# A channel phase whose small work on PE stands behind whole groups of 24 dense products

## The chip, the cores and the metric

One Trainium2 chip, and one core of it. The metric is device time in microseconds (us) of one launch; the median of three runs of the kernel before is 2696.9 us (2691.5 to 2698.01). A kernel has five engines that run their own instruction streams in order and meet only at semaphores: PE (matrix products), DVE (vector), ACT (scalar functions), POOL (general) and SP, which here issues every DMA.

## The reference, cut to what matters

One decoder layer on a prompt of 2048 tokens and on 8 sequences of 4 sampled tokens. A single input projection feeds three groups of heads: A, a sliding-window attention, B, a Mamba-2 state-space mixer, and C, a dilated sliding-window attention. Their outputs are joined, projected and added, and a squared-ReLU MLP follows.

```
proj = rmsnorm(h) @ w_in                       # columns for A, C, z, xbc, dt
oa   = banded_attention(qa, ka, va, 128, sink)
oc   = combine(dilated attention, dilations 1, 4, 16)
xbc  = silu(causal_dwconv(xbc))                # B: depthwise convolution of width 4
y    = ssd_chunked(x, dt, A, B, C)             # B: scan in chunks of 128 tokens
ob   = rms_normalize(y * silu(z)) * g
h    = h + concat(oa, ob, oc) @ w_out
h    = h + square(relu(rmsnorm(h) @ w_up)) @ w_down
```

Every float32 product of matrices is made of three float16 products: each factor is split into a high and a low half, and high*high, high*low and low*high are added.

## The kernel before, in words

The kernel has two stages. `tokens` computes the projection columns of A and C. `core`, which starts some 330 us into the span, has a **channel phase**, and then output projection and MLP in four blocks of 512 tokens. The change is in the channel phase.

The channel phase computes the columns of B, transposed (channels on partitions): for each of four blocks `n` of 512 tokens there are twelve **groups** `i`. A group is eight slices of the contraction by three float16 products, so 24 dense products of 128x128 by 128x512 into one PSUM bank (`channels`, line 2207, products in line 2204). Groups 0 to 7 of a block are convolved; groups 8 to 11 are the columns of z and are not. A group is handed out as two **halves** of 12 products each: the plan yields the unit `("col", n, i, half)` twice. ACT takes the finished group out of PSUM only at the second half (`take_col`, lines 1543 and 1550), and DVE convolves it there (`conv`, line 1921, three taps, then a copy of the last three columns). After groups 0, 4 and 8 a `silu` unit follows on ACT (lines 1559 and 1560), with a load of its table before and another after it.

Between the halves the plan puts **slots** of other work, which use the six "spare" PSUM banks and belong to attention, to the scan of the sampled tokens, to the chunked scan and to the joining of the attention branches:

- `("att", first, end, k)`: slot k does one step of each of four tiles, in this order on PE: values of tile k-3 (`give_values`, line 2297), transposes of the probabilities of tile k-2 (`turn_p`, line 2309), scores of tile k-1 (`score`, line 2323), transposes of q and k of tile k (`turn_qk`, line 2335). On DVE the same slot copies the output of tile k-3 (lines 1830 and 1831), adds bias and takes the maximum of tile k-1 (lines 1847 and 1854), makes the low half of the probabilities of tile k-2 (line 1866, which the values of the **next** slot wait for), and the low half of q and k of tile k (line 1872, which the scores of the next slot wait for). On ACT it makes the high halves (lines 1626 and 1631) and the exponentials of tile k-1 (line 1638), which the transposes of the next slot wait for.
- `("sscan", part)`: seven parts of the sampled tokens' scan. Parts 0 and 3 to 6 have products on PE into banks that attention uses too (part 0: lines 2366 to 2378, part 1: 2388 and 2392, parts 3 to 6: 2402).
- `("scan", c, part)`: three parts for each chunk c of 128 tokens. On DVE part 0 ends in the mixing matrix (lines 1982 to 1995) that the products of part 1 on PE (line 2438) wait for, and part 2 is the normalisation (PE line 2452, DVE lines 2016 and 2019).
- `("weigh", t)` and `("turn", t)`: the join of the attention branches (PE line 2537).

Which slot stands where is laid down by hand in `plan` of `core`: `beside` maps the number of a half, 24n + 2i + half, to the slots due behind it. The first sixteen attention tiles advance by 1.5 halves for each slot, so they fall by turns behind a first half and a second half; the next ones advance by 2 halves; the scan parts by 2, 1 and 1. Every engine, SP too, runs through the same list of units in order, each taking its own share of a unit. A slot that waits on PE thus holds up the dense products that stand behind it.

The weights of a group come from DRAM through `ring`, five slots fetched ahead by SP; `load_qkv` fetches the q, k, v rows of a tile two slots ahead, three buffers in turn.

Of the kernel before, what the change touches and what calls it, by code (L numbers as in the profile page):

```python
# [649 lines left out]
def core(nc, io, before):  # L650

    with ExitStack() as ctx:
# [210 lines left out]
        def att_slots(first, end):  # L863
            return [("att", first, end, k) for k in range(first, end + 3)]

        def scan_parts(c):
            return [("scan", c, part, 0) for part in range(3)]

        def joins(b):
            out = []  # L870
            for t in range(4 * b, 4 * b + 4):
                out += [("weigh", t, 0, 0), ("turn", t, 0, 0)]
            return out

        def plan():

            beside = collections.defaultdict(list)
            at = 1.0
            for slot in att_slots(0, att_end[0]):
                beside[int(at)].append(slot)  # L880
                at += 1.5
            for slot in att_slots(att_end[0], att_end[1]):
                beside[int(at)].append(slot)
                at += 2
            for k in range(7):
                beside[15 + 2 * k].append(("sscan", k, 0, 0))
            for c in range(4):
                for part, gap in zip(scan_parts(c), (2, 1, 1)):
                    beside[int(at)].append(part)
                    at += gap  # L890
            for unit in joins(0):
                beside[int(at)].append(unit)
                at += 2 if unit[0] == "weigh" else 0
            for n in range(4):
                for i in range(12):
                    for half in range(2):
                        yield "col", n, i, half
                        if half and i % 4 == 0 and (n or i):
                            yield "silu", n if i else n - 1, i // 4 - 1 if i else 2, 0
                        if n == 0 and i in (3, 6) and half == 0:  # L900
                            yield "dt", i // 6, 0, 0
                        yield from beside.pop(24 * n + 2 * i + half, [])
            yield "silu", 3, 2, 0
            for n in sorted(beside):
                yield from beside[n]
            for i in range(KT):
                yield "out", 0, i, 0
            yield "sum", 0, 0, 0
            for b in range(NB):
                beside = iter(())  # L910
                if b + 1 < NB:
                    some = [[s] for s in att_slots(att_end[b + 1], att_end[b + 2])]
                    for c in range(4 * b + 4, 4 * b + 8):
                        x1, x2, x3 = scan_parts(c)
                        some += [[x1], [], [x2], [x3]]
                    j = joins(b + 1)
                    some += [[j[0]], [], [j[1], j[2]], [], [j[3], j[4]], [], [j[5], j[6]], [], [j[7]]]
                    some += [[]] * (56 - len(some))
                    if b == 1:
                        some[1] = some[1] + [("sq", 0, 0, 0)]  # L920
                        for k in range(16):
                            some[3 + 3 * k] = some[3 + 3 * k] + [("split", k, 0, 0)]
                            some[5 + 3 * k] = some[5 + 3 * k] + [("sk", k // 2, k % 2, 0)]
                    if b == 2:
                        for k in range(3):
                            some[2 * k] = some[2 * k] + [("sx", k, 0, 0)]
                        for k in range(16):
                            some[8 + 2 * k] = some[8 + 2 * k] + [("split", 16 + k, 0, 0)]
                            some[9 + 2 * k] = some[9 + 2 * k] + [("sv", k // 2, k % 2, 0)]
                        some[41] = some[41] + [("se", 0, 0, 0)]  # L930
                    beside = iter(some)
                for q in range(4):
                    for f in range(HF):
                        yield "up", b, HF * q + f, 0
                        yield from next(beside, [])
                    for i in range(KT):
                        yield "down", b, KT * q + i, 0
                        if q < 3:
                            yield from next(beside, [])
                            continue  # L940
                        if i >= 1:
                            yield "y", b, i - 1, 0
                        if i >= 2 and b + 1 < NB:
                            yield "out", b + 1, i - 2, 0
                assert not list(beside)
                if b + 1 < NB:
                    yield "out", b + 1, 6, 0
                    yield "y", b, 7, 0
                    yield "out", b + 1, 7, 0
                    yield "sum", b + 1, 0, 0  # L950
            yield "tail", NB - 1, 0, 0
            yield "y", NB - 1, 7, 0
            yield "tail", NB - 1, 1, 0

        units = list(plan())


# [1727 lines left out]
```

## Time and profile before

| | |
|---|---|
| median of 3 runs | 2696.9 us (2691.5 to 2698.01) |
| the profiled execution, its own time | 2695.12 us |
| its span in the trace | 2693.2 us |
| mean granted clock of TensorE | 0.962 |
| PE busy | 2476.5 us, 92% of the span |
| DVE, ACT, POOL busy | 44%, 31%, 10% of the span |
| channel phase in the trace | 340 to 787 us |

The profile is a recording of one execution. "Idle before <- releaser" on a row is how long the engine had stood still before that instruction and whose work ended it. The start of a row is in us from the start of the span. A product on PE overlaps the one before it, so a run of 12 dense products is written with 2.75 us, while the next work can start 2.6 us after its start; a run of 24 with 5.34 and 5.18. PEclk is the clock that TensorE was granted, as a share of full speed (1.0 is 2.4 GHz, 0.5 is 1.2 GHz).

### The profile page before, as it was taken

What the parts mean: (1) busy time and instruction counts of PE and PEld (TensorE: products, weight loads), DVE (VectorE), ACT (ScalarE), POOL (GpSimd) and SP (SyncE); (2) the same over time, 40 slices, a digit from 0 to 9 for tenths busy, and PEclk for the clock granted to TensorE, in tenths of its full rate; (3) what the DMA queues carried; (4) which work ended last, traced back from release to release, by engine and by line L of the source; (5) the groups of instructions that cost most, each with busy time, mean ns of one, the idle gap of its engine ahead of it and who ended that gap; (6) DMA issues with size and microseconds to landing.
All of it is one profiled execution on the core that took longest, in us unless ns stands there. A gap on an engine that the chain in (4) does not pass through costs nothing.

```text
span 2693.2 us, 43459 instructions
## 1 busy us (share of the span) xinstructions
PE 2476.5 (92%) x17747; PEld 1459.6 (54%) x17747; DVE 1194.0 (44%) x2780; ACT 843.8 (31%) x1528; POOL 278.5 (10%) x306
## 2 busy tenths in 40 slices
PE   7799679798878999999899999897999999899999
PEld 4355336354434555544455554443655446688887
DVE  4245345466634767752354564105556620322222
ACT  4332244265343543431243331114342211301110
POOL 0011213011101211000111110011201000000000
PEclk9899888899999999999999999998999999999999
DMA  6335373455554566776434465433445544222222
GB/s 220 120 115 183 135 236 127 161 188 165 171 185 158 197 199 212 252 235 211 127 110 138 146 175 155 152 125 96 156 154 169 163 150 124 79 95 95 95 95 85
DMA packets 342822, 414.33 MB, mean 154 GB/s; under 512 B 60704, under 2 KB 271520, under 8 KB 342369
## 3 DMA queue, kind: packets, MB, share of 16 engines
q1 hardware_dynamic: 342624, 411.55, 47.5%
q8 instruction: 142, 2.33, 0.4%
q14 instruction: 56, 0.45, 0.1%
HBM read 304.19 MB, written 107.30 MB: 153 GB/s over the span
## 4 chain that ended last, share of the span: by engine, by line
PE 71%; DVE 6%; ACT 3%; issue 3%; DMA 2%; SPq 2%; POOL 0%; POOLq 0%; DVEq 0%; ACTq 0%
PE core_dense L2204 60%; PE core_spare L2309 2%; PE core_spare L2323 1%; PE core_dense L2229 1%; PE core_spare L2335 1%; PE core_spare L2297 1%; PE core_spare L2458 1%; DVE core_col L1921 1%; DMA core_js<-scratch_sums 1%; DVE core_h L1815 1%; DMA core_ring<-scratch_kept_w 1%; DVE core_r L1792 1%; PE core_spare L2438 1%; DVE core_p L1847 0%; ACT core_p L1638 0%
## 5 line engine op out<-in xcount | busy, mean ns | idle before, releaser
L2204 PE MATMUL core_dense<-core_u,core_ring 128*128 128x512 f16 (+2 forms) x4800 | 884.1, 344 | 26.2 <-DVE core_u L1788 17.7
L2204 PEld LDWEIGHTS core_dense<-core_u,core_ring 128*128 128x128 f16 x4800 | 472.0, 99 | 404.0 <-issue 46.2
L2204 PE MATMUL core_dense<-core_r_hi,core_ring 128*128 128x512 f16 (+2 forms) x2560 | 651.4, 340 | 2.5 <-DVE core_h L1815 2.5
L2204 PE MATMUL core_dense<-core_r_lo,core_ring 128*128 128x512 f16 (+2 forms) x1280 | 435.4, 340 | 0.0
L2204 PEld LDWEIGHTS core_dense<-core_r_hi,core_ring 128*128 128x128 f16 x2560 | 251.0, 98 | 198.6 <-issue 7.6
L2204 PE MATMUL core_dense<-core_pu,core_ring 128*128 128x512 f16 x1152 | 272.2, 394 | 30.1 <-DMA core_pu<-scratch_u 22.5
L1815 DVE SCALAR_TENSOR_TENSOR core_h<-core_dense,core_h 128x512 f32<-128x512 f32 (+2 forms) x160 | 94.3, 590 | 424.9 <-PE core_dense L2204 424.6
L1603 ACT ACTIVATE core_r<-core_dense 128x512 f32<-128x512 f32 (+2 forms) x160 | 82.4, 515 | 545.4 <-PE core_dense L2204 545.3
L1803 DVE TENSOR_TENSOR core_r<-core_r 128x512 f32<-128x512 f32 (+2 forms) x160 | 96.9, 605 | 335.4 <-ACT core_r L1603 334.9
L2204 PEld LDWEIGHTS core_dense<-core_pu,core_ring 128*128 128x128 f16 x1152 | 115.6, 101 | 166.7 <-issue 27.7
L564 PE MATMUL tok_prod<-tok_w_hi,tok_u 128*128 128x512 f16 (+1 forms) x768 | 203.4, 355 | 0.0
L2204 PEld LDWEIGHTS core_dense<-core_r_lo,core_ring 128*128 128x128 f16 x1280 | 125.5, 98 | 93.7 <-issue 1.3
L1779 DVE SCALAR_TENSOR_TENSOR core_ring<-core_staged,core_ring 128x1024 f16<-128x1024 f32 x72 | 90.1, 1253 | 127.6 <-ACT core_ring L1530 126.5
L564 PE MATMUL tok_prod<-tok_w_lo,tok_u 128*128 128x512 f16 (+1 forms) x384 | 135.9, 354 | 0.0
L1638 ACT ACTIVATE core_p<-core_p,core_neg 128x256 f32<-128x256 f32 (+1 forms) x256 | 99.7, 461 | 92.0 <-DVE core_neg L1854 91.4
L1471 POOL TENSOR_TENSOR core_v_hi<-core_qkv,core_ones 128x256 f16<-128x256 f32 (+1 forms) x82 | 62.9, 767 | 524.7 <-DMA core_qkv<-out_tok 273.5
L1921 DVE SCALAR_TENSOR_TENSOR core_col<-core_conv_raw,core_cw,core_col 128x512 f32<-128x512 f32 x96 | 75.5, 786 | 92.6 <-ACT core_conv_raw L1550 90.3
L1507 POOL TENSOR_TENSOR core_ssum<-core_ssum,core_r 128x512 f32<-128x512 f32 (+1 forms) x28 | 35.9, 1283 | 743.6 <-ACT core_r L1583 743.6
L564 PEld LDWEIGHTS tok_prod<-tok_w_hi,tok_u 128*128 128x128 f16 x768 | 75.9, 101 | 67.0 <-issue 7.1
L1806 DVE TENSOR_TENSOR core_r_lo<-core_r,core_r_hi 128x512 f16<-128x512 f32 (+2 forms) x160 | 99.2, 620 | 17.0 <-DVE core_r L1803 0.5
L1847 DVE CUSTOM_DVE_ANT_0 core_p<-core_spare,core_bias 128x256 f32<-128x256 f32 (+1 forms) x256 | 81.2, 372 | 31.4 <-PE core_spare L2323 28.9
L1573 ACT ACTIVATE core_h<-core_dense 128x512 f32<-128x512 f32 (+2 forms) x40 | 20.7, 517 | 221.6 <-PE core_dense L2204 217.2
(299 smaller groups left out, 2736.8 us busy)
## 6 DMA issues: line engine op xcount, KB each, us to landing
core_ring<-scratch_kept_w SPq DMA_DIRECT2D x264, 512.0 KB, 4.3
scratch_kept_w<-core_ring SPq DMA_DIRECT2D x72, 512.0 KB, 5.6
core_qkv<-out_tok SPq DMA_DIRECT2D x48, 384.0 KB, 5.7
core_staged<-in_w_up SPq DMA_DIRECT2D x32, 512.0 KB, 4.7
core_staged<-in_w_down SPq DMA_DIRECT2D x32, 512.0 KB, 5.1
out_tok<-tok_tok SPq DMA_DIRECT2D x16, 644.0 KB, 3.0
core_piece<-in_c_kt SPq DMA_DIRECT2D x32, 288.0 KB, 4.0
core_piece<-in_c_v SPq DMA_DIRECT2D x16, 576.0 KB, 4.5
```

What stands on the lines that cost most here:

```text
L564: last = pe.matmul(bank[0:nt, 0:w], l, r[:, k, c0:c0 + w], start=k == 0 and i == 0, stop=k == KT - 1 and i == 2, skip_group_check=True)
L1471: pool.tensor_tensor(hi, v, ones[:, 0:w].rearrange("p (h d) -> p h d", d=HD), ALU.mult).then_inc(vh_ready, 1)
L1603: act.activation(r[:, n % 2, 0:w], bank_of["up", b, f, q][:, 0:w], ACT.Relu, scale=1.0 / (WS * HS)).then_inc(r_ready, 1)
L1638: last = act.activation(p[:, hh, cols], p[:, hh, cols], ACT.Exp, bias=neg[:, hh:hh + 1])
L1779: dve.scalar_tensor_tensor(ring[:, q % R, :, 1, :], w_raw[n % RW], WS, ring[:, q % R, :, 0, :], ALU.mult, ALU.subtract).then_inc(lo_split, 1)
L1803: dve.tensor_tensor(r2[:, n % 2, 0:w], r[:, n % 2, 0:w], r[:, n % 2, 0:w], ALU.mult).then_inc(r2_ready, 1)
L1806: dve.tensor_tensor(r_lo[:, f % HF, off:off + w], r2[:, n % 2, 0:w], r_hi[:, f % HF, off:off + w], ALU.subtract).then_inc(rl_ready, 1)
L1815: dve.scalar_tensor_tensor(here, bank_of["down", b, i, q][:, 0:w], HS * HS / WS, here, ALU.mult, ALU.add).then_inc(down_added, 1)
L1847: last = dve.tensor_tensor_reduce(p[:, hh, cols], spare[1 + bank][:, :].rearrange("p (a c) -> p a c", c=2 * P)[:, at, cols], bias[:, BIAS_ ...
L1921: dve.scalar_tensor_tensor(dst, conv_raw[:, i, j:j + 512], cw[:, i, j:j + 1], dst, ALU.mult, ALU.add).then_inc(tap, 1)
L2204: ins = pe.matmul(bank, w[:, k, part, :], s, start=first and j == 0, stop=last and j == 2, skip_group_check=True)
L2309: last = pe.transpose(spare[3 + b][:, at:at + P], p[:, 2 * b + hh, half * P:(half + 1) * P], ident[:, :])
```

## The change

Slots are no longer taken out of `beside` behind each half. Behind a second half, the slots due behind the first half and those due behind the second are taken, in this order. Nothing is added to or removed from the list: the 689 units are the same.

```diff
                         if n == 0 and i in (3, 6) and half == 0:
                             yield "dt", i // 6, 0, 0
-                        yield from beside.pop(24 * n + 2 * i + half, [])
+                        if half:
+                            yield from beside.pop(24 * n + 2 * i, []) + beside.pop(24 * n + 2 * i + 1, [])
             yield "silu", 3, 2, 0
```

Fourteen slots move one half later: the attention slots 1, 2, 5, 6, 9, 10, 13, 14, 17 and 18 of the first sixteen tiles, and part 2 of the scan of chunks 0 to 3. The units around the places where two slots now stand together, before on the left and after on the right (`col 0,5,1` is the second half of group 5 of block 0; nothing is quoted where the order is the same):

```
before                                       after
col 0,2,0  att 2  col 0,2,1  att 3           col 0,2,0  col 0,2,1  att 2  att 3
col 0,5,0  att 6  col 0,5,1  att 7           col 0,5,0  col 0,5,1  att 6  att 7
col 0,7,0  att 9  col 0,7,1  sscan 0         col 0,7,0  col 0,7,1  att 9  sscan 0
col 0,8,0  att 10 col 0,8,1  silu            col 0,8,0  col 0,8,1  silu
           att 11 sscan 1                               att 10 att 11 sscan 1
col 0,10,0 att 13 col 0,10,1 sscan 3         col 0,10,0 col 0,10,1 att 13 sscan 3
col 0,11,0 att 14 col 0,11,1 att 15 sscan 4  col 0,11,0 col 0,11,1 att 14 att 15 sscan 4
col 1,1,0  att 17 col 1,1,1  sscan 6         col 1,1,0  col 1,1,1  att 17 sscan 6
col 2,7,0  scan 0,2 col 2,7,1  scan 1,0      col 2,7,0  col 2,7,1  scan 0,2 scan 1,0
col 2,9,0  scan 1,2 col 2,9,1  scan 2,0      col 2,9,0  col 2,9,1  scan 1,2 scan 2,0
col 2,11,0 scan 2,2 col 2,11,1 scan 3,0      col 2,11,0 col 2,11,1 scan 2,2 scan 3,0
```

Slots 1, 5 and 17 move alone from behind the first half to behind the second half of their group, slot 18 to the place where the first slot of the next sixteen-row chain (`att 16,28,16`) stands, and part 2 of chunk 3 to the place of `weigh 0`, which has no work on PE. The `dt` units stay behind their first halves.

## Rows read from the trace of the kernel before

**Rows 1.** The page: the chain that ended last, share of the span by engine
```profile
PE 71%; DVE 6%; ACT 3%; issue 3%; DMA 2%; SPq 2%; POOL 0%; POOLq 0%; DVEq 0%; ACTq 0%
```

**Rows 2.** Waits of PE, 339 to 787 us: total us, times, longest us
```profile
PE core_spare L2335 <- DMA core_qkv<-out_tok: 12.8, 1, 12.8
...
PE core_dense L2204 <- DMA core_ring<-scratch_kept_w: 7.5, 1, 7.5
PE core_spare L2297 <- DVE core_p_lo L1866: 5.4, 2, 3.7
...
PE core_spare L2323 <- DVE core_qk_t L1872: 1.5, 1, 1.5
PE core_spare L2309 <- DVE core_dec L1938: 0.9, 1, 0.9
```

**Rows 3.** Timeline of PE, slot 5 (start us, us, instructions)
```profile
387.15 0.19 PE L2297 MATMUL core_spare<-core_v_hi,core_p_hi 128*128 128x65 f16 x1 [3.69 <-DVE core_p_lo L1866]
...
390.27 5.92 PE L2204 MATMUL core_dense<-core_pu,core_ring 128*128 128x512 f16 x24
```

**Rows 4.** Timeline of PE, slots 8 and 9
```profile
410.24 0.19 PE L2297 MATMUL core_spare<-core_v_hi,core_p_hi 128*128 128x65 f16 x1
...
412.10 2.75 PE L2204 MATMUL core_dense<-core_pu,core_ring 128*128 128x512 f16 x12
416.58 0.19 PE L2297 MATMUL core_spare<-core_v_hi,core_p_hi 128*128 128x65 f16 x1 [1.73 <-DVE core_p_lo L1866]
...
418.71 2.75 PE L2204 MATMUL core_dense<-core_pu,core_ring 128*128 128x512 f16 x12
```

**Rows 5.** Timeline of DVE in the same stretch
```profile
411.59 2.60 DVE L1921 SCALAR_TENSOR_TENSOR core_col<-core_conv_raw,core_cw,core_col 128x512 f32<-128x512 f32 x3 [1.26 <-ACT core_conv_raw L1550]
...
415.73 0.75 DVE L1866 TENSOR_TENSOR core_p_lo<-core_spare,core_p_hi 128x256 f16<-128x256 f32 x2
416.40 0.68 DVE L1872 TENSOR_TENSOR core_qk_t<-core_spare,core_qk_t 128x512 f16<-128x512 f32 x1
```

**Rows 6.** Timeline of ACT around the silu behind group 8, block 0
```profile
432.47 0.60 ACT L1550 ACTIVATE core_col<-core_dense 128x512 f32<-128x512 f32 x1 [0.45 <-PE core_dense L2204]
...
437.61 0.66 ACT L1626 ACTIVATE core_p_hi<-core_spare 128x256 f16<-128x256 f32 x2
...
438.62 1.28 ACT L1638 ACTIVATE core_p<-core_p,core_neg 128x128 f32<-128x128 f32 x4
```

**Rows 7.** Timeline of PE, slot 15 behind group 11, block 0
```profile
474.37 0.19 PE L2297 MATMUL core_spare<-core_v_hi,core_p_hi 128*128 128x65 f16 x1
...
478.60 2.21 PE L2402 MATMUL core_spare<-core_grown,core_b_tok 32*128 32x256 f32 x8 [2.19 <-DVE core_qk_t L1872]
```

**Rows 8.** Timeline of DVE in slot 15
```profile
477.00 0.74 DVE L1866 TENSOR_TENSOR core_p_lo<-core_spare,core_p_hi 128x256 f16<-128x256 f32 x2
```

**Rows 9.** Timeline of PE, chunks 1 and 2 of the scan
```profile
674.90 2.75 PE L2204 MATMUL core_dense<-core_pu,core_ring 128*128 128x512 f16 x12
677.49 1.05 PE L2452 MATMUL core_spare<-core_m,core_ones 128*128 128x128 f32 x8
...
682.07 5.34 PE L2204 MATMUL core_dense<-core_pu,core_ring 128*128 128x512 f16 x24
689.56 0.45 PE L2438 MATMUL core_spare<-core_dec,core_xdt 128*64 128x128 f32 x4 [2.15 <-issue]
```

**Rows 10.** Timeline of DVE there
```profile
681.98 0.68 DVE L1982 TENSOR_TENSOR core_xdt<-core_spare,core_small 128x512 f32<-128x512 f32 x1
```

**Rows 11.** Windows (us, busy and count of PE, PEld, DVE, ACT, POOL, clock, DMA, GB/s)
```profile
434.20:439.20 5.00, 5.00 (x73) 4.76 (x72) 1.92 (x10) 4.96 (x8) 0.00 (x0) 1.00 0.40 147
439.20:447.80 8.60, 8.60 (x74) 8.28 (x73) 0.28 (x1) 0.70 (x3) 0.00 (x0) 0.50 0.61 207
387.10:390.30 3.20, 3.06 (x33) 2.38 (x34) 1.65 (x8) 1.37 (x5) 0.81 (x2) 0.64 0.96 352
```

**Rows 12.** Timeline of the SP queue ahead of slot `att 16,28,16`
```profile
517.74 1.71 SPq L1195 DMA_DIRECT2D core_qkv<-out_tok  x3
```

## The prediction

> **What bounds the kernel now.** I read the page's chain first: 71% of the span is PE [rows 1], so time is lost where PE stands still or runs slowly. The change touches only the channel phase, so I read PE's waits there next. Two of them are DMAs, for the second weight group (7.5 us) and for the q, k, v rows of the next chain of tiles (12.8 us). The others come from a slot that reached PE before DVE or ACT had finished what the slot before it had asked for: 5.4 us in two waits for the low half of the probabilities, 1.5 us for q and k, 0.9 us for the sampled scan [rows 2]. Then I followed one such wait in the timeline.
>
> The pattern is slots 8 and 9 [rows 4]. Group 6 ends at 410.24, and slot 8 takes PE until 412.10, so 1.86 us for a slot that waits for nothing. A half of 12 products follows (2.59 us of cover). Slot 9 may start its values only at 416.58, 1.73 us late, because ACT and DVE first deal with the group that has just ended: the convolution's taps fill DVE from 411.59 to 414.19, and only after the output copies and the maxima does the low half of the probabilities come out at 416.48, and the low half of q and k at 417.08 [rows 5]. So **6.34 us after a convolved group's end** the next slot can begin, whatever PE does meanwhile, and at 6.84 us the bank of q and k is free.
>
> **The change, part by part.** No instruction is added or removed; only cover moves. A half less of it stands between some slots, and a half more between others.
>
> *Cover gained.* Slots 5 and 9 now come behind a whole group (5.18 us), so PE gets to them 1.86 + 5.18 = 7.04 us after the group before ended, later than 6.34. Slot 5's wait of 3.69 us goes, and with it the slow stretch behind it: the slot took 3.12 us instead of 1.86, and the group after it 5.92 instead of 5.34 [rows 3, 9], so 1.84. Slot 5's wait is longer than slot 9's because DVE also has the steps of `dt` there, queued behind the convolution of group 2 and slot 3; after the change that convolution is over sooner, before slot 3, so I count the `dt` steps as done in time. From slot 8's end to slot 9's end took 6.61 us [rows 4] against 2.59 + 1.86: 2.2 back. Slot 10's 0.9 goes [rows 2]. Slot 1's 1.5 brings nothing: PE then waits for weights that arrive when they did. In all **-8.6 us**.
>
> *Cover lost.* Each pair stands behind one group. The second slot waits until 6.34 us after that group's end and then takes 2.13 us (416.58 to 418.71), so the pair ends at 8.47 us, against 3.72 for two slots that wait for nothing: +4.75.
> - Slots 2 and 3: +4.7 (slot 2 has no values yet, which shortens both sides).
> - Slots 6 and 7: +4.75, and some 0.2 more, as the silu behind group 4 now also makes slot 6 wait: **+5.0**.
> - Slots 10 and 11: no convolution here, but ACT must first do the silu with its two table loads. ACT begins to take group 8 at 432.47, starts the high halves at 437.61 and ends the exponentials at 439.90 (438.62 + 1.28), so 5.1 and 7.4 us after its start, and some 0.2 more after the group's end [rows 6]. The transposes of slot 11 wait for the latter, and the pair ends at some 9.1: **+5.3**.
> - Slots 14 and 15: neither convolution nor silu. Slot 15's own rows show the bare chain: low half at 477.74, 3.37 us after the group's end at 474.37 [rows 7, 8]. The pair ends at 5.5: **+1.8**.
> - Part 0 of the sampled scan behind slot 9 needs the q-k bank, free 6.84 us after the group's end; slot 9 ends at 1.86: **+5.0**. Part 3 behind slot 13 waits as part 4 does today behind slot 15, 2.19 us [rows 7]: **+2.2**.
>
> Together +24.0. Part 6 behind slot 17 and slot 18 ahead of the next chain need nothing that is late.
>
> *Scan.* With part 2 of a chunk directly ahead of part 0 of the next, DVE's normalisation stands ahead of the next mixing matrix. Today DVE begins chunk 2's part 0 at 681.98 [rows 10], 7.1 us after chunk 1's products ended at 674.90; it began 4.5 us after the normalisation's products at 677.49 [rows 9]. After the change that is 5.18 + 4.5 = 9.7 us, so 2.6 later; of this I take 2.2, since POOL's share, which DVE meets in the middle, then overlaps less. Chunk 1, whose convolution is in the way today already, I put at 1.3 (estimate, half of 2.6). The bounds are 0, if DVE's lag is not what part 1 waits for (its wait of 2.15 us is put down to "issue"), and 3 x 2.6. **+5.7.** Part 2 of chunk 3 feeds nothing before the join, whose rows come by DMA.
>
> *Clock.* Behind the 3.69 us wait the granted clock was 0.64 over slot 5's stretch, a mix of the two levels, and it cost the 1.84 us above; behind 1.73 us nothing is slow [rows 3, 4, 11]. The pairs 2-3, 6-7, 10-11, the sampled part 0 and the scan of chunks 2 and 3 (2.15 + 2.2) get waits of 4 to 5 us: 6 x 1.84 = 11.0. Part 1 of the sampled scan runs at 1.0 for 5.0 us and at 0.5 (1.2 GHz) for 8.6 us, with the same 73 products in each [rows 11]; if it starts at 0.5 behind the late slot 11, its first half costs 3.6 more. **+14.6.** Bounds: nothing, and the second rival. The Trainium skill ("TensorE: Matmul & The Clock Gate", Part 1) says that the ramp's penalty is under 1% of a typical span and should not be fitted. By it the sum would lose these 14.6 and give 2716. The row of slot 5 disagrees: 1.84 us for one wait, and here there are six.
>
> *The sum.* -8.6 + 24.0 + 5.7 + 14.6 = +35.7. The profiled execution took 2695.1 us, 1.8 under the median of the runs; 2695.1 + 35.7 = 2730.8, and I say **2730**. SP's own order hardly matters: weights are five groups ahead and q, k, v two slots.
>
> **The rivals.** *Swallowed.* The 12.8 us wait ahead of the next chain [rows 2] could take up delays from before it. Against it: the loads are issued at 517.74 [rows 12], and in the unit list SP comes to them only behind the stores of part 6 of the sampled scan, which PE's delay pushes along. If their arrival stayed where it is, of -8.6 + 24.0 + 4 x 1.84 + 3.6 = 26.4 only 13.6 would remain, and with the scan's 5.7 + 3.7 it is 2718.
>
> *The clock stays low longer.* If behind each of the six waits the slot (1.26) and half a group (2.59 more at half rate) are slow, 6 x 3.85 = 23 replaces 11, and the time is 2742. The Trainium skill's same page ("HAM oscillation") describes a PE that loses its clock at every one of a row of waits. The trace so far shows one full group that was only 0.58 us slower.
>
> *Not slower: the bare chain.* If, with a whole group to drain their queues, ACT and DVE served each pair as they serve slot 15, with the group's own evacuation and convolution out of the way, all four pairs would cost 1.8, both scan parts 2.2, and the chunked scan nothing: 7.2 + 4.4 - 8.6 = +3.0, so 2698, and no wait would be long enough to slow the clock. For it: slot 15's chain is that short [rows 7, 8]. Against it: the unit list puts the group's evacuation and taps ahead of the slots behind it, on both engines, at the very moment at which the pair starts [rows 5]. It decides where the low half appears: at 3.4 or at 6.3 us after the group's end. If moreover nothing were waited for at all, -8.6 would remain, 2686.
>
> That the change does nothing can be left out, as the order of 14 slots differs.
>
> **How the numbers follow.** Forecast 0.68; swallowed 0.10; clock low for longer 0.10; not slower 0.12, of it 0.04 for a time under 2687. A measurement of this kernel can tell about 0.3%, 8 us, from no change; so faster 0.04, same 0.08, slower 0.88. For the range: without any clock term 2716, without the scan term too 2711, and "swallowed" with the low end of the scan about 2709; at the top 2742, and 4 more if the scan takes 3 x 2.6 with it. 2709 to 2746.
>
> **What would show it.** Right: slots 3, 7 and 11 with PE idle 4 to 5 us before line 2297, released by the low half of the probabilities; the sampled part 0 idle 5 us for the q-k bank; slots 5 and 9 without a wait; line 2438 some 4.4 us late twice; the granted clock of the phase below today's; the end of the phase (787 us) some 35 us later, and everything behind it merely shifted. Wrong: waits of 1.5 us or less at these slots; the wait for the q, k, v rows much shorter than 12.8; or a changed length of the stretch behind the channel phase.

## The result and the profile after

The changed kernel takes **2728.1 us** (median of 4 runs, 2725.2 to 2731.4), against 2696.9 for the one before (2691.5 to 2698.0, 4 runs). The ratio is 1.0125, with a 95% interval of 1.0107 to 1.0142: 31 us slower by the medians, 34 by the ratio. The profiled executions, 2730.1 and 2695.1 us, differ by 35.0. The line numbers of after are one higher from line 902 on.

The page of after shows the same kind of chain as [rows 1], with PE at its head and hardly changed shares:

```profile
PE 72%; DVE 6%; ACT 4%; issue 2%; SPq 2%; DMA 1%; POOL 0%; POOLq 0%; DVEq 0%; ACTq 0%
```

Where the time went is read from windows with the same work in both. A window begins where the one before it ends, each time with the first dense product of a stage: of the channel phase, of group 2, of the group behind `att 16,28,16`, of the one behind part 0 of chunk 0's scan, of the ones behind part 1 of chunk 3 and behind `turn 3`, and the end. Windows of before (us, busy and count of PE, PEld, DVE, ACT, POOL, clock, DMA, GB/s):

```profile
339.99:362.88 22.89, 13.86 (x69) 6.30 (x70) 7.18 (x19) 4.89 (x10) 3.45 (x6) 0.87 0.82 250
362.88:525.23 162.35, 136.23 (x1029) 81.43 (x1030) 82.64 (x301) 67.38 (x151) 30.33 (x41) 0.87 0.50 168
525.23:630.32 105.09, 103.00 (x883) 58.21 (x882) 62.99 (x206) 60.43 (x116) 15.69 (x23) 0.99 0.55 176
630.32:710.00 79.68, 64.90 (x407) 39.74 (x403) 50.44 (x109) 35.68 (x46) 14.93 (x11) 0.91 0.51 156
710.00:754.83 44.83, 31.49 (x146) 15.12 (x145) 31.91 (x100) 16.67 (x25) 1.27 (x1) 0.94 0.64 189
754.83:2693.23 1938.40, 1847.18 (x13546) 1103.29 (x13544) 821.64 (x1846) 549.77 (x968) 164.32 (x172) 0.98 0.47 149
```

The same windows of after:

```profile
340.22:363.33 23.11, 14.08 (x68) 6.37 (x69) 7.10 (x19) 4.78 (x10) 3.46 (x6) 0.80 0.83 262
363.33:557.19 193.86, 151.37 (x1030) 91.92 (x1031) 83.76 (x301) 67.48 (x151) 29.55 (x41) 0.77 0.41 140
557.19:662.06 104.87, 102.79 (x883) 58.08 (x881) 62.98 (x206) 60.44 (x116) 15.70 (x23) 0.99 0.53 177
662.06:750.16 88.10, 69.09 (x406) 42.79 (x403) 49.74 (x112) 36.96 (x47) 14.91 (x12) 0.89 0.47 148
750.16:793.61 43.45, 33.47 (x146) 15.60 (x144) 30.37 (x94) 15.38 (x24) 0.71 (x1) 0.88 0.57 173
793.61:2728.19 1934.58, 1843.67 (x13547) 1102.38 (x13544) 823.24 (x1847) 549.73 (x968) 164.64 (x172) 0.98 0.46 149
```

The second window, the attention tiles and the sampled scan (the **front** from here on), is 31.5 us longer: PE stands still for 42.5 in place of 26.1 us (+16.4) and is busy for 15.1 us more with the same 1030 products, at a mean clock of 0.77 in place of 0.87. The chunked scan is 8.4 us longer (+4.2 idle, +4.2 busy). The joins are 1.4 us shorter, and the last window is 3.8 us shorter, where PE's busy time is 3.5 less with the same products; the order there is the same.

Waits of PE, 339 to 830 us, after (total us, times, longest):

```profile
...
PE core_spare L2439 <- DVE core_dec L1996: 18.4, 4, 5.4
PE core_spare L2336 <- DMA core_qkv<-out_tok: 12.9, 1, 12.9
PE core_spare L2538 <- DVE core_jt L2053: 10.0, 4, 5.0
PE core_spare L2298 <- DVE core_p_lo L1867: 9.4, 2, 5.0
...
PE core_spare L2298 <- issue: 6.3, 3, 4.6
PE core_spare L2367 <- DVE core_qk_t L1873: 4.8, 1, 4.8
PE core_spare L2403 <- DVE core_qk_t L1873: 4.4, 2, 2.2
```

The wait for the q, k, v rows is as long as in [rows 2]. SP issues those loads 32.1 us later than in [rows 12], as its timeline of after shows:

```profile
549.80 1.69 SPq L1196 DMA_DIRECT2D core_qkv<-out_tok  x3
```

The places one by one, timeline of PE after. The first five are slot 3, slot 7, part 0 of the sampled scan behind slot 9, slot 11 and part 3 behind slot 13; then come slot 15 and, in the chunked scan, part 1 of chunk 2:

```profile
376.95 0.21 PE L2298 MATMUL core_spare<-core_v_hi,core_p_hi 128*128 128x65 f16 x1 [4.34 <-DVE core_p_lo L1867]
...
408.43 0.22 PE L2298 MATMUL core_spare<-core_v_hi,core_p_hi 128*128 128x65 f16 x1 [5.02 <-DVE core_p_lo L1867]
...
432.68 1.01 PE L2367 MATMUL core_spare<-core_ident,core_xbc 128*32 128x128 f32 x4 [4.83 <-DVE core_qk_t L1873]
...
452.45 0.22 PE L2298 MATMUL core_spare<-core_v_hi,core_p_hi 128*128 128x65 f16 x1 [4.58 <-issue]
...
491.99 1.96 PE L2403 MATMUL core_spare<-core_dec,core_b_tok 32*128 32x256 f32 x8 [2.20 <-DVE core_qk_t L1873]
...
505.13 0.19 PE L2298 MATMUL core_spare<-core_v_hi,core_p_hi 128*128 128x65 f16 x1 [1.45 <-issue]
...
723.60 0.70 PE L2439 MATMUL core_spare<-core_dec,core_xdt 128*64 128x128 f32 x4 [3.80 <-DVE core_dec L1996]
```

No values of slot 5 or 9 wait any more. Two windows of after show the clock, the first over group 8, the second over part 1 of the sampled scan:

```profile
438.00:446.00 8.00, 8.00 (x31) 3.12 (x31) 2.11 (x10) 0.80 (x2) 2.20 (x4) 0.66 0.00 0
...
456.40:473.60 17.20, 17.20 (x146) 16.55 (x146) 1.49 (x6) 1.76 (x5) 0.00 (x0) 0.50 0.19 70
```

Group 8 takes 7.9 us until the next slot, where the group before it takes 5.2. Part 1 takes 17.2 us at 0.50 from its start, where [rows 11] shows 5.0 us at 1.00 and 8.6 at 0.50: 3.6 us more.

### The profile page after: what moved, and what is told of

Same layout as the page of the kernel before. It is cut to its first block, busy times and chain, and to the rows that moved or that the text cites. A ratio compares the mean times of both kernels' runs of the same rounds, so it can differ in the third digit from the quotient of the medians.

```text
span 2728.2 us, 43459 instructions
## 1 busy us (share of the span) xinstructions
PE 2494.9 (91%) x17747; PEld 1473.0 (54%) x17747; DVE 1194.4 (44%) x2780; ACT 843.7 (31%) x1528; POOL 277.6 (10%) x306
## 4 chain that ended last, share of the span: by engine, by line
PE 72%; DVE 6%; ACT 4%; issue 2%; SPq 2%; DMA 1%; POOL 0%; POOLq 0%; DVEq 0%; ACTq 0%
PE core_dense L2205 60%; PE core_spare L2310 2%; PE core_spare L2324 1%; PE core_dense L2230 1%; PE core_spare L2336 1%; PE core_spare L2298 1%; PE core_spare L2459 1%; DVE core_col L1922 1%; DVE core_h L1816 1%; PE core_spare L2439 1%; DMA core_ring<-scratch_kept_w 1%; DVE core_p L1848 1%; PE core_spare L2393 1%; DVE core_r L1793 1%; PE core_spare L2440 0%
## 5 line engine op out<-in xcount | busy, mean ns | idle before, releaser
L2205 PE MATMUL core_dense<-core_pu,core_ring 128*128 128x512 f16 x1152 | 276.8, 401 | 31.3 <-DMA core_pu<-scratch_u 22.2
L1606 ACT ACTIVATE core_r_hi<-core_r 128x512 f16<-128x512 f32 (+2 forms) x160 | 88.0, 550 | 5.1
```

What stands on the lines that cost most here:

```text
L1606: act.activation(r_hi[:, f % HF, off:off + w], r[:, n % 2, 0:w], ACT.Square).then_inc(rh_ready, 1)
L2205: ins = pe.matmul(bank, w[:, k, part, :], s, start=first and j == 0, stop=last and j == 2, skip_group_check=True)
```

## The experiments

**One stage at a time.** `front_only` has the new order in blocks 0 and 1, `scan_only` in blocks 2 and 3.

```diff
-                        if half:
+                        if n >= 2:
+                            yield from beside.pop(24 * n + 2 * i + half, [])
+                        elif half:
                             yield from beside.pop(24 * n + 2 * i, []) + beside.pop(24 * n + 2 * i + 1, [])
```

(`scan_only` has `n < 2` there.)

> Only the channel blocks 0 and 1 (the attention tiles and the scan of the sampled tokens) have the new order; blocks 2 and 3 (the chunked scan) have the old one. The delays add up in place (forecast): the trace of the changed kernel is 31.9 us later than the one of before at the first slot of the next chain of tiles, and nothing behind takes that up, so 2696.9 + 31.9 = 2729 us (2726 to 2732). Rival, the later stages swallow part of it: the changed kernel gave back 5.3 us between the joins and 920 us, and if that were slack which any delay uses up, this kernel would come out near 2724. Two rows decide: the wait for the q, k, v rows (12.8 us in both kernels) and the waits of the joins.

> Only blocks 2 and 3 have the new order: part 2 of a chunk stands directly ahead of part 0 of the next. The forecast had 5.7 us of waits and 3.7 of clock for it; the trace of the changed kernel shows 8.2 us from 630 us to the end of chunk 3's products, and then 1.5 less in the joins. If the parts are independent, 2696.9 + 6.7 = 2703.6 us (2700 to 2706). Rival: the joins give more of it back when the front is undelayed (their waits were 12.9 us before and 10.0 after), so that 2699 or less is left, not to be told from no change.

Measured: 2721.9 us (2719.9 to 2725.4) and 2701.1 (2696.3 to 2703.9), the kernel before in these runs 2695.9; ratios 1.010 (1.0085 to 1.0115) and 1.002 (1.0011 to 1.003). By the medians the stages cost 26.0 and 5.3 us, together 31.3, and the change costs 31.2: they add up. But the 2721.9 us of `front_only` is 7 us under the expectation and nearer its rival's 2724. In its trace the front is as long as in the changed kernel (194.0 us), and the rows' wait is 13.0, so nothing is swallowed there. The joins' waits, the other row that was to decide, are 8.8 us in place of 12.9, and with them the stretch from the front's end to the end of the joins is 2.0 us shorter than in the kernel before: so much of the rival is right. The last window is 5.3 us shorter, 4.1 of it in PE's busy time, although its work is the same. In `scan_only` the joins' waits are 10.0 as in the change, so its rival, that more is given back there, did not come true.

The trace of `scan_only` shows how far a single profile can mislead. Its front has the order of before, yet the window of the front reads:

```profile
362.30:529.24 166.94, 140.69 (x1029) 85.07 (x1030) 83.06 (x301) 67.33 (x151) 30.59 (x41) 0.84 0.48 163
```

Idle time is 26.25 us, as before (26.12); busy time is 4.5 us longer, at 0.84 in place of 0.87. The same instructions in the same order get a different clock from one execution to the next. The Trainium skill ("TensorE: Matmul & The Clock Gate", Part 1) says of the start of a kernel that the number of products that run at the low clock varies from run to run. Here the trace shows the like in the middle of a kernel, 4.5 us of busy time. So of the 15.1 us of busy time above, some 4.5 may be owed to the one execution of before that was profiled.

**The order on ACT and DVE.** In `slots_first` PE and SP keep the changed order; ACT and DVE take the attention slots of the first chain ahead of the evacuation, the taps and the silu of the group that has just ended.

```diff
+        def held_back():
+            held = []
+            for u in units:
+                if u[0] == "att" and u[1] == 0:
+                    yield u
+                    continue
+                if u[0] != "silu":
+                    yield from held
+                    held = []
+                if u[0] == "silu" or u[0] == "col" and u[3]:
+                    held.append(u)
+                else:
+                    yield u
+            yield from held
...
-                for kind, b, i, k in units:
+                for kind, b, i, k in taking:
```

> The changed kernel, PE's and SP's order as it is, but ACT and DVE take the attention slots of the first sixteen tiles ahead of the evacuation, the convolution and the silu of the group that has just ended. Forecast's theory (the taps and the silu in front make the second slot of a pair late, 6.3 us behind the group's end): the chain shrinks to that of slot 15, 3.4 us, so slots 3, 7 and 11 wait some 1.5 us in place of 4.3 to 5.0, each pair costs 1.8, the sampled scan's part 0 waits 2 in place of 4.8, and the clock stays up: 4 x 1.8 + 2.0 + 2.2 - 8.6 = 2.8 for the front in place of 31.9, so 2728 - 29 = 2699 us (2697 to 2706). Rival, the pair itself is the cost (two slots' own work behind one group, whatever stands ahead of it on DVE and ACT): the waits stay at 4 to 5 us and the time near 2728. In between: if only the attention waits shrink and the sampled scan's stay with the clock falling behind it, 2712.

Measured: 2717.2 us (2711.3 to 2721.2), ratio 1.0079 (1.0063 to 1.0094). Measured against the kernel before, that is 10 us better than the change by the medians and 12 by the ratios, not 29. Waits of PE, 339 to 560 us:

```profile
PE core_spare L2316 <- DVE core_p_lo L1885: 6.1, 2, 4.7
...
PE core_spare L2316 <- issue: 2.9, 2, 1.4
PE core_spare L2385 <- DVE core_qk_t L1891: 2.1, 1, 2.1
```

The slots behaved as forecast where taps or silu alone had been in the way: slot 3 waits 1.49 us (4.34 in the change), slot 11 waits 1.45 (4.58 in the change, where the view names no releaser; that ACT's work for group 8 is behind it is shown here), part 0 of the sampled scan 2.1 (4.83). The 4.7 us is slot 7, and my edit made it: the silu of group 4, held back behind slot 5, now falls ahead of slot 6's high halves on ACT:

```profile
398.76 1.28 ACT L1578 ACT_TABLE_LOAD   x1
400.06 1.91 ACT L1578 ACTIVATE core_col<-core_col 128x2048 f32<-128x2048 f32 x1
401.98 1.28 ACT L1579 ACT_TABLE_LOAD   x1
403.28 0.66 ACT L1645 ACTIVATE core_p_hi<-core_spare 128x256 f16<-128x256 f32 x2
```

So what stands ahead of the pair on ACT and DVE is what makes it late; a pair with nothing ahead of it still waits some 1.5 us. But the clock came back only in part with the waits: in the front PE is busy for 145.7 us, against 151.4 in the change and 136.2 before. The stretch of slot 9, part 0 and group 8 has one wait of 2.1 us, and group 8 still takes 7.38 us, at 0.72:

```profile
364.65:541.21 176.56, 145.74 (x1030) 87.86 (x1031) 82.45 (x301) 67.20 (x151) 29.85 (x41) 0.82 0.45 153
...
432.87:440.25 7.38, 7.38 (x31) 3.02 (x31) 2.64 (x13) 0.80 (x2) 2.20 (x4) 0.72 0.00 0
```

The front is 17.3 us shorter than the change's, but this execution as a whole only 8.9 us; of the rest, 4.7 us lie in the last window, whose work and order are the same.

**Filling the waits.** `filled` puts 12 dense products, `fill_whole` 24, between the two slots of four places. The products belong to the next group, which begins anew behind the place, so their result is thrown away.

```diff
+                            due = beside.pop(24 * n + 2 * i, []) + beside.pop(24 * n + 2 * i + 1, [])
+                            for u in due:
+                                if n == 0 and i in (2, 5, 7, 8) and u == due[1]:
+                                    yield "fill", n, i + 1, 0
+                                yield u
...
-                    if kind == "col":
+                    if kind in ("col", "fill"):
                         channels(b, i, k)
```

> The changed kernel, with 12 dense products more on PE between the two slots of the pairs 2-3, 6-7, 10-11 and between slot 9 and the sampled scan's part 0: the first half of the next group, whose result is thrown away, since the group begins anew behind the pair. It adds 4 x 2.6 = 10.4 us of work on PE and takes nothing away. Forecast's theory of the clock (it falls behind idle stretches of 4 to 5 us, and that is the 15 us by which PE's busy time in the front exceeds that of before): the products lie in the waits of 4.3 to 5.0 us, the rest of each wait is 2.4 us or less, the clock stays up, and the time falls by some 11 us to 2717 (2713 to 2722), with the slots' starts where they were in relation to their group's end. Rival, the low clock has nothing to do with these waits, or lasts whatever PE does: the products change nothing or cost their own time, 2728 to 2738.

Measured: 2729.8 us (2725.9 to 2732.5), ratio 1.0127 (1.0112 to 1.0142): no gain. The windows of the front and of group 8:

```profile
362.17:555.76 193.59, 161.20 (x1077) 95.15 (x1078) 83.39 (x301) 67.31 (x151) 29.83 (x41) 0.81 0.41 140
...
435.26:442.44 7.18, 7.18 (x31) 2.95 (x31) 2.11 (x10) 0.80 (x2) 2.20 (x4) 0.74 0.01 2
```

Idle time fell by 10.1 us (42.5 to 32.4), so the 10.4 us of products did lie in the waits, none of which is over 2.3 at these places. But without them PE's busy time is 150.8, as in the change (151.4), and group 8 is slow here too (7.18 us, at 0.74). The forecast had read the low clock as the price of waits of 4 to 5 us; here it comes without them.

> The changed kernel, with a whole group's 24 dense products, thrown away, between the two slots of the pairs 2-3, 6-7, 10-11 and between slot 9 and the sampled scan's part 0 (the next group, which then begins anew). The kernel with only 12 there showed waits of 2.3 us or less and the clock low all the same, so the forecast's reading, that the clock falls behind idle stretches of 4 to 5 us, does not hold. New theory: it falls where dense products are thin over a longer stretch, small products and idle time alike. Then 24 of them between the slots keep it up: each place costs the 5.2 us of the products less the 4.3 to 5.0 us of its wait, 4 x 0.5 = 2 us in all, and gives back the slow time around the four places, which the trace of the changed kernel puts at some 12 us (groups 3, 6, 8 longer by 0.9, 0.5, 2.7; slots 3, 7 and part 0 by 1.2, 0.9, 1.7; the first half of part 1 by 3.6): 2728 - 10 = 2718 us (2714 to 2722). Rival, the clock in this stretch has another cause than what stands between the slots: 2729 to 2735.

> The kernel with 24 thrown-away products in four places once more, for its six times lie apart (2714.8 and 2717.8, the profiled one, against 2725.4 to 2731.3). In that profile PE's busy time from group 2 to the next chain's first group, without the 20.7 us of added products, was 137.5 us, about that of before (136.2), against 151.4 in the changed kernel; its waits were 23.6 against 42.5. If the clock in this stretch can go either way in the same order of instructions, a second profile near the upper times has the same waits and a busy time some 10 us longer. If it is at the lower times again, the busy time is that of the first. Should the waits differ, it is not the clock.

Measured: 2727.1 us (2714.8 to 2731.3, six runs) and, for the same kernel once more, 2723.2 (2721.2 to 2726.8); ratios 1.0111 (1.0092 to 1.013) and 1.0117 (1.01 to 1.0135). The expected 2718 us was missed. The fronts of the two profiled executions, of 2717.8 and 2721.2 us; under the second stands its group 8 (timeline of PE):

```profile
359.73:541.56 181.83, 158.24 (x1126) 93.01 (x1126) 83.85 (x301) 67.51 (x151) 29.94 (x41) 0.87 0.43 149
```

```profile
359.53:541.66 182.13, 158.33 (x1125) 93.08 (x1126) 84.00 (x301) 67.52 (x151) 29.91 (x41) 0.87 0.43 149
...
427.86 5.35 PE L2210 MATMUL core_dense<-core_pu,core_ring 128*128 128x512 f16 x24
```

Without the 96 added products (20.7 us) PE is busy for 137.5 us, as in the kernel before, and the front is 12 us shorter than the change's. With a whole group between the slots, then, the clock of these places stayed up, twice. The ratios fell by only 0.0014 and 0.0008 against the change's, 2 to 4 us, though, which lies within the intervals, and both profiles are of runs at the low end of their set. The mean granted clock that every run has on record differs: in the six runs it was 0.961 and 0.960 in the two under 2720 us and 0.955 to 0.958 in the four longer ones. So the longer executions had a lower clock; in which stretch, no trace here shows.

**One place undone.** `undo_9` has slot 9 back between the halves of group 7.

```diff
-                        if half:
+                        if n == 0 and i == 7:
+                            yield from beside.pop(24 * n + 2 * i + half, [])
+                        elif half:
```

> The changed kernel with slot 9 back between the halves of group 7, so that the sampled scan's part 0 stands behind a half again. The forecast priced this place at 5.0 us of wait and 1.8 of clock, less 2.2 that slot 9 gained: 2728 - 4.6 = 2723.5 us. The trace of the changed kernel shows more hanging on it: 5.4 us up to group 8, 2.7 us by which group 8 is slow, and 3.6 us of part 1 of the sampled scan that runs slow from its start. If these come from the place too: 2728 - 11 = 2717 us (2714 to 2720). Between 2722 and 2725 the forecast's price is right and the slow group 8 has another cause.

Measured: 2725.7 us (2723.9 to 2726.6), ratio 1.0113 (1.0098 to 1.0128). The interval overlaps the change's (1.0107 to 1.0142), so the run times show no gain. In the profile the front is 4.2 us shorter than the change's 193.86, near the 4.6 that the forecast had for this place; the 11 us are not there. The wait of slot 9 is back, and group 8 is as fast as any (window of the front, and timeline of PE):

```profile
363.55:553.22 189.67, 149.47 (x1029) 90.75 (x1030) 83.61 (x301) 67.46 (x151) 29.96 (x41) 0.80 0.41 142
...
425.44 0.19 PE L2300 MATMUL core_spare<-core_v_hi,core_p_hi 128*128 128x65 f16 x1 [2.05 <-DVE core_p_lo L1869]
...
434.61 5.35 PE L2207 MATMUL core_dense<-core_pu,core_ring 128*128 128x512 f16 x24
```

But slot 11 waits 4.58 us as in the change, and part 1 runs at the low clock all the same; the group behind part 3 then takes 8.2 us in place of 6.9. So what the clock gave back at one place was in part lost again at another.

**A slot that gains cover.** `slot5_alone` is the kernel before with slot 5 alone moved to where the change has it.

```diff
-                beside[int(at)].append(slot)
+                beside[int(at) + (slot[3] == 5)].append(slot)
```

> The kernel before with one slot moved: slot 5 behind the second half of group 4, where the change puts it; slot 6 stays between the halves of group 5. The forecast counted 5.5 us of gain for this slot by itself: 2694 - 5.5 = 2688.5 us. Rival: the cover that slot 5 gains is taken from slot 6, which then stands one half behind a group with a convolution and a silu; slot 6 waits some 2 to 4 us (the silu's table loads keep ACT 4.5 us), and the time is 2691 to 2695, no gain that can be told.

Measured: 2693.1 us (2687.3 to 2700.3) against 2692.5, ratio 1.0007 (0.9996 to 1.0019): no gain. Slot 5's wait falls from 3.69 to 1.08 us, and slot 6 waits 2.63 in its place (timeline of PE, slots 5 and 6):

```profile
383.14 0.19 PE L2297 MATMUL core_spare<-core_v_hi,core_p_hi 128*128 128x65 f16 x1 [1.08 <-issue]
...
390.65 0.21 PE L2297 MATMUL core_spare<-core_v_hi,core_p_hi 128*128 128x65 f16 x1 [2.63 <-DVE core_p_lo L1866]
```

Cover given to one slot was taken from the next. In the change slot 6 moves on too, and the wait ends up in front of slot 7.

**Versions without a pair.** `before_taps` is the kernel before, with ACT and DVE taking a finished group behind an attention slot of the first chain, or a chunk's part 0, that follows it directly (as in `slots_first`, but the silu stays). `rows_ahead` is the kernel before with the next chain's first three tiles loaded as early as within a chain:

```diff
-                        while next_qkv < min(k + 3, i):
+                        while next_qkv < min(k + 3, i + RQ if b == 0 else i):
```

> The kernel before, PE's and SP's order as it is, but ACT and DVE take the evacuation and the taps of a finished group behind an attention slot of the first sixteen tiles, or a chunk's part 0, that stands directly behind that group; the silu stays. The forecast's reason for its gain and loss (the taps in front of a slot hold its low halves back by some 3 us), turned into a version without any pair: slot 5's wait of 3.7 us falls by 2 to 3 and its slow stretch of 1.8 goes, slot 9's 1.7 goes, and the waits of chunks 0 and 1 (5.3 and 5.1 us before line 2438) fall to the 2.2 us of chunks 2 and 3: 2696 - 2.4 - 1.8 - 1.7 - 6 = 2684 us (2680 to 2689). Rival, the taps only move: the group's evacuation comes later, the slots behind a first half then meet the taps, and the waits appear there: 2693 to 2700.

> The kernel before, with the q, k, v rows of the next chain's first three tiles loaded two slots ahead of it, as within a chain, in place of behind the stores of the sampled scan. Forecast: its wait of 12.8 us was issued late, behind those stores, and could therefore swallow nothing. If that is so, the wait goes almost wholly, and 1.4 us of slow clock behind it: 2696 - 13.5 = 2682 us (2679 to 2687). Rival, the rows are late for another reason (a queue, or the buffers of the tiles before), or PE meets another wait there: 2690 or more.

Measured: `before_taps` 2689.9 us (2684.4 to 2692.5) against 2693.4, ratio 0.9984 (0.9976 to 0.9993), a third of what was expected. In the scan the waits before part 1 fell as expected, to 8.8 us in four:

```profile
PE core_spare L2455 <- issue: 8.8, 4, 2.3
...
PE core_spare L2314 <- DVE core_p_lo L1883: 5.1, 2, 2.8
```

In the attention the rival was right: slot 9's wait is gone and slot 5's is 2.8, but slot 7 now waits 2.3, and the sum is 5.1 where it was 5.4 [rows 2]. Besides, part 0 of the sampled scan now waits where it had not (timeline of PE):

```profile
420.93 0.60 PE L2383 MATMUL core_spare<-core_ident,core_xbc 128*32 128x128 f32 x4 [1.50 <-DVE core_qk_t L1889]
```

`rows_ahead` gave 2682.1 us (2679.3 to 2684.4), ratio 0.9953 (0.9941 to 0.9965), as expected: the 12.8 us wait is gone, but a wait of 3.2 us for the exponentials now stands there.

`best` has both edits; `best_spaced` has besides three halves in place of two from a chunk's part 0 to its part 1 and from a weigh to its turn:

```diff
-                for part, gap in zip(scan_parts(c), (2, 1, 1)):
+                for part, gap in zip(scan_parts(c), (3, 1, 1)):
...
-                at += 2 if unit[0] == "weigh" else 0
+                at += 3 if unit[0] == "weigh" else 0
```

> The kernel before with two edits together that each came out faster than it: ACT and DVE take a finished group behind the slot that stands directly behind it, and the next chain's first rows are loaded ahead of the sampled scan's stores. They touch different waits (slots 5 and 9 and line 2438; line 2335), so the gains of 3.5 and 11.4 us should add: 2694 - 15 = 2679 us (2675 to 2683). Rival, the first gain was an accident of the clock and goes: 2682 or more.

> The same with more cover for the chunked scan and the joins: three halves in place of two between part 0 and part 1 of a chunk, and three in place of two between a weigh and its turn; the last turn then stands behind half 91 of 96, before behind 83. If cover is what these places lack, the four waits of 2.2 us before part 1 go, and most of the 12.4 us of the joins (2.6 us more cover for each of four): 2679 - 8.8 - 8 = 2662 us (2658 to 2668). Rival, the later joins make the output projection wait for their rows by as much: 2670 to 2680.

Measured: 2676.6 us (2674.5 to 2679.6), ratio 0.9941 (0.9928 to 0.9954), and **2661.7 us** (2660.0 to 2666.2), ratio 0.9887 (0.9872 to 0.9902). Both came out as expected, the gains of the two edits add up, and both versions beat both kernels. Before part 1 of the scan 0.4 us is left of the waits. In their place, waits of 1.9 and 1.2 us for ACT stand before dense products, one of 2.6 before a normalisation, and one of 2.4 before a part 0, whose bank part 2 gives back later. The joins wait 3.5 us in all, and the later joins did not hold up the output projection (waits of PE, 339 to 860 us):

```profile
PE core_spare L2554 <- DVE core_jt L2069: 3.5, 4, 1.8
...
PE core_spare L2438 <- ACT core_rms L1713: 2.4, 1, 2.4
...
PE core_spare L2455 <- issue: 0.4, 1, 0.4
```

## Why the prediction was right, and where it was not

The forecast of 2730 us for a measured 2728.1 came from the right sum of waits and, in part, the wrong reason for the clock. That the total is so near is luck in part: in the profiles the front's clock cost 6.0 us more than forecast, the waits of the front 0.8 and the scan 1.0 us less, and 5.2 us were given back that the forecast did not have.

- **Cover lost, +24.0.** Right. The waits at the six places are 4.34, 5.57 (slot 7 with 0.55 of slot 6), 4.83, 4.84 (slot 11 with 0.26), 2.20 and 1.45: 23.2 us, of which 0.55 had stood in front of slot 7 before. Its reason, taps and silu ahead of the pair, is shown by `slots_first`, where slots 3 and 11 and part 0 lost 2.7 to 3.1 us each of their waits when the order on ACT and DVE alone was turned.
- **Cover gained, -8.6.** Right as a sum: the waits of slots 5 and 9 and slot 10's 0.9 are gone. But slot 5 gains nothing by its own move, as `slot5_alone` shows: without the next slot's move the wait is passed on. Idle time of the front rose by 16.4 us; the forecast's waits alone, -6.8 + 24.0, make 17.2.
- **Scan, +5.7 and 3.7 of clock.** Too large by 1 us in the profile (+4.2 and +4.2) and by 4 in the medians of `scan_only` (5.3 us together). The four waits of line 2439 grew from 14.7 to 18.4 us and are put down to the mixing matrix, so DVE's lag is what part 1 waits for. Chunks 2 and 3 waited 1.65 us longer each, put at 2.2; chunk 1, put at 1.3, waited 0.3 longer.
- **Clock, +14.6.** The step that failed, in its reason. The forecast read the 0.64 behind one wait of 3.69 us as the price of a wait, and counted six such waits. `filled` halved the waits at four places and left PE's busy time at 150.8 us; `slots_first` has group 8 slow behind a wait of 2.1; `fill_whole` brought the busy time to 137.5. [Rows 11] had shown it already: in part 1 of the sampled scan the clock fell to 0.50 among small products, with PE busy all the time. In the trace of after, two slots and their wait, or slot 9 and part 0, keep PE from dense products for 9 to 12 us at each of the four places, and the clock over these stretches is 0.66 to 0.74. That it is not the length of the wait alone is shown; how much the small products count and how much the idle time, no run separates. For the front the forecast had 9.1 us of clock, slot 5's 1.84 taken off; measured are 15.1 by the profile of before and 10.7 by that of `scan_only`. The 3.6 us for part 1 came out exactly. The Trainium skill ("TensorE: Matmul & The Clock Gate", Part 1) puts the ramp's penalty at under 1% of a typical span. The 15.1 us that the change adds are 0.6% of 2728 us, so nothing here contradicts the bound, and yet they are over two fifths of the 35.0 us between the two profiles, and the 2716 that the prediction got by leaving the clock out is 12 us short.
- **Given back, not forecast.** 1.4 us in the joins, whose waits fell from 12.9 to 10.0, and 3.8 behind them, in the profiles. A changed length of the stretch behind the channel phase was one of the prediction's signs of being wrong. The runs do not bear it out as an effect of the change: with the same order there this stretch took 1933.0 to 1939.2 us in the profiles of `front_only`, `scan_only`, `slot5_alone` and `slots_first`, and 1938.4 and 1934.6 in before and after. The difference is mostly PE's busy time (1843.1 to 1848.9 us).
- **The rivals.** *Swallowed* fell: the rows' wait stayed (12.8 and 12.9), because SP issued the loads 32.1 us later. `rows_ahead` shows that the lateness is in SP's order, since the wait went when the issue was moved. *Clock low for longer*, 2742, would have had 17.2 us in the front and was near with 15.1 in the profile of before, but not with 10.7, and not in the time. *Not slower* needed the bare chain of 3.4 us, and the waits were three times that of slot 15.

## What to carry to other kernels

Behind a finished group, ask first what the helper engines must do with that group itself. Here the second of two slots behind one group waited 4.3 to 5.0 us, and some 3 of these went to the group's evacuation, taps or silu, not to the slots. More cover for one slot is worth nothing where the next stands closer for it. Spacing pays where what moves later holds nothing up, as in `best_spaced`. When a change moves small products together, read the granted clock over the whole stretch and not only behind its waits: here it was low also where PE had small products and no wait.

## What the hardware showed

The clock of TensorE was 0.87 or 0.84 over the same front with the same order of instructions. PE was busy for 4.5 us longer at the lower one, while the idle time agreed within 0.2 us. In all its runs here the kernel before took 2687 to 2699 us, and the mean granted clock that is on record for every run was lower in the longer ones: 0.964 at 2687.2 us, 0.960 at 2699.4. And 96 products more, thrown away, went with a front that was 12 us shorter in two profiles: the idle time was 18.9 us shorter, and the other products took 13.9 us less, at 0.87 in place of 0.77. The run times of that kernel show no such gain.
